# Layer norm statistics from Gram products of the rounded residual, spread back over the partitions by identity products

## The chip, the cores and the metric

The kernel runs on all 8 cores of one Trainium2 chip. Each core computes its own share, two context sequences and one latent sequence, with the same program and without talking to the others. The metric is the device time of the slowest core in microseconds (us), as a median over executions. TensorE is called PE below, VectorE DVE, ScalarE ACT, GpSimd POOL and SyncE SP.

## What is computed

Four layers of a post-norm transformer backbone. A layer mixes by windowed attention and a pooling branch, then runs a convolutional feed-forward; both results are added to the residual and layer-normed:

```python
def _layer_norm(x, g, b):
    mu = jnp.mean(xf, axis=-1, keepdims=True)
    var = jnp.mean(jnp.square(xf - mu), axis=-1, keepdims=True)
    y = (xf - mu) * lax.rsqrt(var + LN_EPS) * g + b

def _trunk_layer(...):
    h = x * (1.0 + sc1) + sh1
    q, k, v, p = _project(h, w_in)
    attn = attend(q, k, v)
    pool = _pool_mixer(p, w_pool, pool_scale)
    mix = jnp.concatenate([attn, pool], axis=-1) @ w_out
    x = _layer_norm(DEEPNORM_ALPHA * x + g1 * mix, ln1_g, ln1_b)
    h = x * (1.0 + sc2) + sh2
    ff = _conv_ffn(h, w_up, conv_w, conv_b, w_down)
    x = _layer_norm(DEEPNORM_ALPHA * x + g2 * ff, ln2_g, ln2_b)
```

The width is 1024 and a core has 1536 tokens, 512 of the context (called P) and 1024 of the latent part (S).

## The kernel before, and what sets its order

The residual xT lies with features on the partitions: 8 chunks of 128 features by 1536 tokens, in float32, in SBUF. Every engine has its program written out by hand, in order, and waits on semaphores that count events by name. The four layers run one after another. In each, stage A projects queries, keys and values, stage B does attention and pooling, proj_ln(l, 1) the output projection and the first norm, then come the 44 up tiles of the feed-forward with the first part of the down projection between them, and proj_ln(l, 2) the rest of the down projection and the second norm. So there are 8 runs of proj_ln.

A proj_ln is a loop over steps p on each of PE, DVE and ACT. Steps 0 to 23 are the 24 chunks: token block tb = p // 8 (0 is the context, 1 and 2 the latent half each) and feature chunk dc = p % 8. In step p:

- PE (L641) multiplies 8 weight tiles with 512 tokens into PSUM bank 4 + p % 4: the product of chunk p. Ahead of it, it adds chunk p - 3 to the sums (L611, L613): an all-ones 128x128 matrix times the rounded chunk, and the same matrix times the rounded squares. Each result is 128x512, with the token's sum on every partition alike, in banks 0 and 1 for blocks 0 and 2, in banks 2 and 3 for block 1.
- DVE adds the product to the residual (L1052, residual). At steps 10, 18 and 25 it makes the variance of a block (L1036). From step 12 on it normalises chunk p - 12 (LAG_N is 12): L1063 subtracts the mean and L1065 multiplies by 1/sigma, both from 128x512 tiles in SBUF.
- ACT rounds the chunk to bfloat16 (L821) and its square (L822) into one of 3 buffers each. At steps 10, 18 and 24 it makes the mean (L804) and its square (L805) from the sums, one or two steps later 1/sigma by a logarithm and an exponential (L811, L813), and from step 12 it writes chunk p - 12 as the next stage's input hT (L836, or the output L832 in the last layer).

A claim of PSUM banks by PE waits until the former user has ended. The banks of the sums end with the variance. The last two chunks' sums (last_sums) stand behind the first up tile, or in the second norm behind two projections of the next layer. In the up stage a tile takes one or two slots of two banks, in turn from the counter ctr, and its slot ends when DVE has done the convolution (L1094). POOL gates the tiles (L359), issues the weight loads into 5 ring buffers and later applies the norm's gain and bias (L367).

## Time and profile before

| | us |
|---|---|
| median of 3 runs (lowest to highest) | 2536.66 (2523.49 to 2757.84) |
| the profiled execution | 2548.37 |
| its span on the slowest core | 2546.5 |
| spans of the 8 cores in it | 2484.0 to 2546.5 |
| granted PE clock of the 8 cores | 0.924 to 0.948 of full |

Busy shares of the span on the slowest core: PE 85%, DVE 59%, ACT 47%, POOL 24%. They are averages over stages that differ: the engines take turns in setting the pace, so the page's shares only say where to look. What counts is which wait ends last in a stage, and the timeline and the chain of waits tell that.

### The profile page before, as it was taken

The page shows a single profiled execution, that of the slowest core. Times are in us where ns is not written, and L with a number is a line of the kernel's source. Part 1 is how long each engine was busy: PE and PEld are TensorE (multiplying, and loading weights), DVE is VectorE, ACT ScalarE, POOL GpSimd, SP SyncE. Part 2 cuts the span into 40 slices and gives each one's busy share as a digit, 9 for nine tenths or more (in the row PEclk, how much of TensorE's full clock was granted, in tenths as well). Part 3 has the DMA queues.
Part 4 walks back from the last instruction along what each step waited for, and adds up shares of the span by engine and source line. Part 5 has one row for each costly group of instructions (what it writes and reads, how often), then busy time and mean ns, then how long its engine had stood idle before and what let it go on. Part 6 is the DMA issues. An engine that isn't in the chain of part 4 may idle for free.

```text
span 2546.5 us, 36074 instructions; the slowest of 8 cores (2484.0 to 2546.5 us)
## 1 busy us (share of the span) xinstructions
PE 2172.5 (85%) x12218; PEld 1020.8 (40%) x12432; DVE 1504.8 (59%) x2031; ACT 1193.9 (47%) x1589; POOL 613.8 (24%) x581
## 2 busy tenths in 40 slices
PE   2778899969878889996997788997997878999895
PEld 1344344434334434443444443443443443444342
DVE  0365866327577586623757758751657657872566
ACT  1465644014657664301465766520456657550347
POOL 1020243114132024301413203530222210540220
PEclk9899888989999988898999998998999988999898
DMA  9590254256112015325622112541732101220502
GB/s 186 121 149 10 34 90 74 44 99 108 34 36 45 18 24 93 64 44 99 108 44 38 32 19 39 96 89 33 129 63 46 34 18 34 36 48 9 99 1 99
DMA packets 34129, 158.31 MB, mean 62 GB/s; under 512 B 5664, under 2 KB 11040, under 8 KB 19104
## 3 DMA queue, kind: packets, MB, share of 16 engines
q0 software_dynamic: 23120, 139.50, 32.2%
q1 hardware_dynamic: 10832, 16.49, 1.9%
q8 instruction: 106, 1.74, 0.3%
q14 instruction: 71, 0.58, 0.1%
HBM read 287.08 MB, written 8.39 MB: 116 GB/s over the span
## 4 chain that ended last, share of the span: by engine, by line
PE 66%; DVE 15%; issue 7%; DMA 5%; ACT 5%; SPq 1%; DVEq 0%; POOL 0%; another core or an unknown queue 0%; ACTq 0%; POOLq 0%
PE ps L446 36%; PE ps L658 11%; PE ps L641 7%; DVE xT L1063 4%; DVE xT L1065 3%; PE ps L587 3%; PE ps L481 2%; DVE xT L1052 2%; DMA xT<-x_in 2%; PE ps L529 2%; DMA ring<-w_up 2%; PE ps L548 1%; SPq L391 1%; PE ps L437 1%; DMA ring<-w_mod 1%
## 5 line engine op out<-in xcount | busy, mean ns | idle before, releaser
L874 ACT ACTIVATE U<-ps,vecs 128x512 f32<-128x512 f32 (+1 forms) x352 | 338.8, 988 | 855.6 <-PE ps L658 524.1
L446 PE MATMUL ps<-hT,ring 128*128 128x512 bf16 x2795 | 665.3, 399 | 42.9 <-DVE U L1094 41.5
L1092 DVE SCALAR_TENSOR_TENSOR U<-ps,vecs,U 128x510 f32<-128x510 f32 (+1 forms) x352 | 356.5, 1013 | 293.4 <-ACT U L874 293.1
L359 POOL TENSOR_TENSOR U<-U 128x512 bf16<-128x512 f32 (+1 forms) x176 | 319.3, 1814 | 714.1 <-ACT U L879 714.1
L446 PEld LDWEIGHTS ps<-hT,ring 128*128 128x128 bf16 x2816 | 285.7, 102 | 409.5 <-issue 181.3
L641 PE MATMUL ps<-U,ring 128*128 128x512 bf16 x1508 | 371.7, 390 | 20.5 <-DVE U L1094 16.9
L1094 DVE SCALAR_TENSOR_TENSOR U<-ps,vecs,U 128x510 f32<-128x510 f32 (+1 forms) x352 | 357.5, 1016 | 37.0 <-DVE U L1092 0.5
L658 PE MATMUL ps<-hT,ring 128*128 128x512 bf16 x1338 | 331.2, 399 | 48.7 <-DMA ring<-w_up 43.7
L446 PE MATMUL ps<-U,ring 128*128 128x512 bf16 x1317 | 290.6, 380 | 2.0 <-DMA ring<-w_dna 0.5
L641 PEld LDWEIGHTS ps<-U,ring 128*128 128x128 bf16 x1536 | 152.7, 100 | 207.4 <-issue 40.7
L658 PEld LDWEIGHTS ps<-hT,ring 128*128 128x128 bf16 x1408 | 140.8, 102 | 219.9 <-issue 102.1
L1052 DVE SCALAR_TENSOR_TENSOR xT<-ps,coef,xT 128x512 f32<-128x512 f32 x192 | 142.9, 748 | 123.5 <-PE ps L641 123.5
L772 ACT ACTIVATE U<-ps 128x1024 bf16<-128x1024 f32 x184 | 183.1, 1025 | 42.4 <-PE ps L529 42.2
L446 PEld LDWEIGHTS ps<-U,ring 128*128 128x128 bf16 x1344 | 131.5, 98 | 159.6 <-issue 5.0
L1108 DVE SCALAR_TENSOR_TENSOR xT<-ps,coef,xT 128x512 f32<-128x512 f32 (+1 forms) x64 | 65.1, 1017 | 218.0 <-PE ps L446 218.0
L821 ACT CAST U<-xT 128x512 bf16<-128x512 f32 x192 | 117.6, 612 | 130.5 <-DVE xT L1052 117.3
L836 ACT ACTIVATE hT<-xT,coef 128x512 bf16<-128x512 f32 x168 | 135.9, 812 | 72.0 <-DVE xT L1065 70.5
L879 ACT ACTIVATE U<-U 128x512 f32<-128x512 f32 (+1 forms) x176 | 147.1, 836 | 25.9 <-DVE U L1094 25.9
L1063 DVE TENSOR_TENSOR xT<-xT,U 128x512 f32<-128x512 f32 x192 | 131.4, 684 | 39.9 <-ACT U L813 39.9
L1065 DVE TENSOR_TENSOR xT<-xT,U 128x512 f32<-128x512 f32 x192 | 133.0, 693 | 20.4 <-DVE xT L1063 0.5
L308 POOL DMA_DIRECT2D ring<-w_mod x48 | 26.8, 562 | 451.6 <-PE ps L446 198.3
L367 POOL TENSOR_SCALAR xT<-xT,vecs 128x512 f32<-128x512 f32 x168 | 135.2, 810 | 0.9
(93 smaller groups left out, 1861.7 us busy)
## 6 DMA issues: line engine op xcount, KB each, us to landing
ring<-w_mod POOLq DMA_DIRECT2D x48, 1024.0 KB, 13.7
ring<-w_up POOLq DMA_DIRECT2D x44, 1024.0 KB, 10.9
ring<-w_dna POOLq DMA_DIRECT2D x16, 896.0 KB, 9.5
ring<-w_out POOLq DMA_DIRECT2D x8, 1024.0 KB, 9.0
ring<-w_dnb POOLq DMA_DIRECT2D x8, 1024.0 KB, 12.5
y<-xT SPq DMA_DIRECT2D x24, 256.0 KB, 2.0
ring<-w_q POOLq DMA_DIRECT2D x4, 1024.0 KB, 9.5
xT<-x_in SPq DMA_DIRECT2D x8, 512.0 KB, 57.2
```

Source lines behind the costliest of these rows:

```text
L359: e.tensor_tensor(out=mT[:, j % HALF, c0:c0 + n], in0=a_buf[:, 0:n], in1=g_buf[:, 0:n], op=ALU.mult).then_inc(S['gated'].sem, S['gated'].d ...
L446: ins = e.matmul(ps[:, 2 * s + h, :], lhs(k), rhs(k, c0 + h * 512, c0 + (h + 1) * 512), start=k == 0, stop=k == k_n - 1)
L641: ins = e.matmul(ps[:, bk, :], w[:, k, (dc % 4) * 128:(dc % 4 + 1) * 128], rhs, start=k == 0, stop=k == 7)
L658: ins = e.matmul(ps[:, bk, :], w[:, k, o + jj * 128:o + jj * 128 + 128], hT[:, k, 0:512], start=k == 0, stop=k == 7)
L772: e.activation(PT[n % 4], flat(s), AF.Exp, scale=SCALE).then_inc(S['expd'].sem, S['expd'].did((l, n)))
L874: e.activation(buf[:, 0:w], src, AF.Identity, bias=vecs[:, cbc + ch:cbc + ch + 1], scale=vecs[:, cwc + ch:cwc + ch + 1]).then_inc(S['ida'] ...
L879: e.activation(g_buf[:, 0:w], g_buf[:, 0:w], AF.Silu).then_inc(S['silu'].sem, S['silu'].did((l, j, sg)))
L1052: e.scalar_tensor_tensor(out=xv, in0=ps[:, bank(('prod',) + k)[0], :], scalar=cf(l % 2, K_G1P if which == 1 else K_G2P, cond, dc), in1=xv, ...
L1063: e.tensor_tensor(out=xv, in0=xv, in1=lnm[tb % 2], op=ALU.subtract).then_inc(S['cent'].sem, S['cent'].did(k))
L1065: e.tensor_tensor(out=xv, in0=xv, in1=lnq[tb % 2], op=ALU.mult).then_inc(S['norm'].sem, S['norm'].did(k))
L1092: e.scalar_tensor_tensor(out=tv[:, :, 1:L], in0=sv[:, :, 0:L - 1], scalar=vecs[:, c_0:c_0 + 1], in1=tv[:, :, 1:L], op0=ALU.mult, op1=ALU.a ...
L1094: e.scalar_tensor_tensor(out=tv[:, :, 0:L - 1], in0=sv[:, :, 1:L], scalar=vecs[:, c_2:c_2 + 1], in1=tv[:, :, 0:L - 1], op0=ALU.mult, op1=A ...
```

## The change

**What is computed otherwise.** For each chunk and each group b of 128 tokens, PE multiplies the rounded chunk with itself: 128 tokens as the stationary side against the same 128 tokens and one column of ones. The diagonal of the accumulated 128x128 product holds each token's sum of squares and the 129th column its sum, with the token on the partition. So ACT makes no squares any more. DVE reads the four diagonals with an identity mask and an accumulating output, makes mean and variance as 128x4 tiles, ACT makes 1/sigma of 128x4, and DVE forms mean/sigma and splits both into a bfloat16 part and its rest. PE then spreads them over the partitions: 16 products of a column repeated 128 times with the identity, into the block's own two banks. The norm is x times the first bank (L1089) minus the second (L1091), read from PSUM.

**What moves.** LAG_N is 13. The rounded chunks have 5 buffers of their own (ybf) in place of 3. The banks are now 2 and 3 for blocks 0 and 2, 0 and 1 for block 1, and they end with the norm of the block's last chunk, not with the variance. GRAM_AT puts the Gram products of chunks 16 to 18 into step 21, 19 into 22 and 20 into 23. Spreads stand ahead of the products of steps 13 and 21, and the third behind the second up tile (in the second norm behind the four query projections). ctr starts at 2 in the up stage, and stage A's banks are renamed. w_pool has one buffer.

```diff
-LAG_N = 12
+LAG_N = 13
+GRAM_AT = {p: [p - 3] for p in range(3, 19)}
+GRAM_AT.update({21: [16, 17, 18], 22: [19], 23: [20]})
...
-            def sums(l, which, p):
+            def gram(l, which, p):
                 tb, dc = p // 8, p % 8
-                s0, s1 = (0, 1) if tb % 2 == 0 else (2, 3)
+                s0 = 2 if tb % 2 == 0 else 0
                 if dc == 0:
-                    claim(('sums', l, which, tb), [s0, s1])
+                    claim(('sums', l, which, tb), [s0, s0 + 1])
...
-                e.matmul(ps[:, s0, :], ones[:], ybf[p % 3][:], start=dc == 0, stop=dc == 7)
-                e.matmul(ps[:, s1, :], ones[:], ysq[p % 3][:], start=dc == 0, stop=dc == 7)
+                for b in range(4):
+                    ins = e.matmul(ps[:, s0 + b // 2, (b % 2) * 130:(b % 2) * 130 + 129], ybf[p % 5][:, b, 0:128], ybf[p % 5][:, b, 0:129], ...)
+            def spread(l, which, tb):
+                e.wait_ge(S['split'].sem, S['split'].at((l, which, tb)))
+                for i in range(8):
+                    for part in (rm_hi, rm_lo):
+                        ins = e.matmul(ps[:, s0 + i // 4, (i % 4) * 128:(i % 4) * 128 + 128], part[:, tb % 2, i:i + 1].to_broadcast([128, 128]), identb[:], ...)
...
                 for p in range(NP):
-                    if p >= 3:
-                        sums(l, which, p - 3)
+                    for q in GRAM_AT.get(p, ()):
+                        gram(l, which, q)
+                    if p in (13, 21):
+                        spread(l, which, (p - 13) // 8)
...
-                ctr[0] = 1
+                ctr[0] = 2
...
                     if i == 0:
                         last_sums(l, 1)
+                    if i == 1:
+                        spread(l, 1, 2)
...
-            def variance(l, which, tb):
-                e.scalar_tensor_tensor(out=lnq[tb % 2], in0=ps[:, s1, :], scalar=1.0 / D, in1=lnq[tb % 2], op0=ALU.mult, op1=ALU.subtract)
-                banks.ended(('sums', l, which, tb), 'stat', k)
+            def statistics(l, which, tb):
+                for b in range(4):
+                    e.scalar_tensor_tensor(out=junk[:], in0=ps[...128 columns...], scalar=1.0 / D, in1=identb[:], op0=ALU.mult, op1=ALU.mult, accum_out=m[:, b:b + 1])
+                    e.wait_ge(S['diag'].sem, S['diag'].at(k + (b,)))
+                e.tensor_scalar(out=m[:, 4:8], in0=column, scalar1=1.0 / D, ...)
+                e.tensor_tensor(out=m[:, 8:12], in0=m[:, 4:8], in1=m[:, 4:8], op=ALU.mult)
+                e.tensor_tensor(out=m[:, 12:16], in0=m[:, 0:4], in1=m[:, 8:12], op=ALU.subtract)
+            def split(l, which, tb):
+                e.tensor_tensor(out=r[:, 4:8], in0=r[:, 0:4], in1=moment[:, tb % 2, 4:8], op=ALU.mult)
+                e.tensor_copy(rm_hi[:, tb % 2, :], r)
+                e.tensor_tensor(out=rm_lo[:, tb % 2, :], in0=r, in1=rm_hi[:, tb % 2, :], op=ALU.subtract)
...
-                e.tensor_tensor(out=xv, in0=xv, in1=lnm[tb % 2], op=ALU.subtract)
+                e.tensor_tensor(out=xv, in0=xv, in1=ps[:, s0, :], op=ALU.mult)
-                e.tensor_tensor(out=xv, in0=xv, in1=lnq[tb % 2], op=ALU.mult)
+                e.tensor_tensor(out=xv, in0=xv, in1=ps[:, s0 + 1, :], op=ALU.subtract)
+                if c == 7:
+                    banks.ended(('sums', l, which, tb), 'norm', k)
```

**First place: PE in steps 19 and 20 of proj_ln before, 20 and 21 after.** Before, L611 and L613 are the two sums and L641 the products; the first L611 waits for the variance of block 0, whose banks block 2 takes over:

```order
L641 MATMUL ps<-U,ring4 128x512 [waits resid]
L641 MATMUL ps<-U,ring4 128x512 x7
L611 MATMUL ps<-U,ones 128x512 [waits stat,ybf]
L613 MATMUL ps<-U,ones 128x512 [waits ysq]
L641 MATMUL ps<-U,ring4 128x512 [waits resid]
L641 MATMUL ps<-U,ring4 128x512 x7
L611 MATMUL ps<-U,ones 128x512 [waits ybf]
L613 MATMUL ps<-U,ones 128x512 [waits ysq]
```

After, L618 are the Gram products, L629 the spread and L661 the products:

```order
L661 MATMUL ps<-U,ring3 128x512 [waits resid]
L661 MATMUL ps<-U,ring3 128x512 x7
L618 MATMUL ps<-ybf1 128x129 [waits norm,yones,ybf]
L618 MATMUL ps<-ybf1 128x129 x3
L618 MATMUL ps<-ybf2 128x129 [waits ybf]
L618 MATMUL ps<-ybf2 128x129 x3
L618 MATMUL ps<-ybf3 128x129 [waits ybf]
L618 MATMUL ps<-ybf3 128x129 x3
L629 MATMUL ps<-identb,rm_hi 128x128 [waits split]
L629 MATMUL ps<-identb,rm_lo 128x128
```

Behind these rows come 14 more of L629 and then the product of step 21. Chunk 16's sums stood in step 19 behind a wait for the variance; now they stand in step 21 behind a wait for the norm of chunk 7, and the spread of block 1 and the product of step 21 stand behind them.

**Second place: DVE in steps 18 to 20 before, 19 to 21 after.** Before, L1052 is residual, L1036 the variance, L1063 and L1065 the norm:

```order
L1052 SCALAR_TENSOR_TENSOR xT<-ps,coef,xT 128x512 [waits prod,h0,x_ld_S2]
L1036 SCALAR_TENSOR_TENSOR U<-ps,U 128x512 [waits stata]
L1063 TENSOR_TENSOR xT<-xT,U 128x512
L1065 TENSOR_TENSOR xT<-xT,U 128x512 [waits cent]
L1052 SCALAR_TENSOR_TENSOR xT<-ps,coef,xT 128x512 [waits prod,h0,x_ld_S3]
L1063 TENSOR_TENSOR xT<-xT,U 128x512
L1065 TENSOR_TENSOR xT<-xT,U 128x512 [waits cent]
L1052 SCALAR_TENSOR_TENSOR xT<-ps,coef,xT 128x512 [waits prod,h0,x_ld_S4]
L1063 TENSOR_TENSOR xT<-xT,U 128x512 [waits stata,resid,ysq]
L1065 TENSOR_TENSOR xT<-xT,U 128x512 [waits cent]
```

After, L1077 is residual, L1058 to L1062 the split, L1089 and L1091 the norm:

```order
L1077 SCALAR_TENSOR_TENSOR xT<-ps,coef,xT 128x512 [waits prod,h0,x_ld_S3]
L1058 TENSOR_TENSOR rm<-rm,moment 128x4 [waits rstd]
L1060 CAST rm_hi<-rm 128x8 [waits diag]
L1062 TENSOR_TENSOR rm_lo<-rm,rm_hi 128x8 [waits diag]
L1089 TENSOR_TENSOR xT<-xT,ps 128x512
L1091 TENSOR_TENSOR xT<-xT,ps 128x512 [waits cent]
L1077 SCALAR_TENSOR_TENSOR xT<-ps,coef,xT 128x512 [waits prod,h0,x_ld_S4]
L1089 TENSOR_TENSOR xT<-xT,ps 128x512
L1091 TENSOR_TENSOR xT<-xT,ps 128x512 [waits cent]
L1077 SCALAR_TENSOR_TENSOR xT<-ps,coef,xT 128x512 [waits prod,h0,x_ld_S5]
L1089 TENSOR_TENSOR xT<-xT,ps 128x512 [waits spread,resid,ybf]
L1091 TENSOR_TENSOR xT<-xT,ps 128x512 [waits cent]
```

The split stands between the residual of step 19 and the norm of chunk 6 and waits for ACT. The residual of step 21 (the last L1077), which waits for the product of step 21, stands right behind the norm of chunk 7.

**Third place: PE behind the second up tile of the first norm.** Before, L658 are context tiles, here the third and the fourth, and L446 latent ones:

```order
L658 MATMUL ps<-hT,ring0 128x512 [waits r_ld0,resid]
L658 MATMUL ps<-hT,ring0 128x512 x15
L658 MATMUL ps<-hT,ring0 128x512 [waits r_ld0,stat]
L658 MATMUL ps<-hT,ring0 128x512 x15
L446 MATMUL ps<-hT,ring2 128x512 [waits r_ld2,hA,conv]
L446 MATMUL ps<-hT,ring2 128x512 x15
L446 MATMUL ps<-hT,ring2 128x512 [waits conv]
```

After, L678 and L449 are the same, and the spread of block 2 stands ahead of the first row:

```order
L678 MATMUL ps<-hT,ring0 128x512 [waits r_ld0,norm]
L678 MATMUL ps<-hT,ring0 128x512 x15
L678 MATMUL ps<-hT,ring0 128x512 [waits r_ld0,norm]
L678 MATMUL ps<-hT,ring0 128x512 x15
L449 MATMUL ps<-hT,ring2 128x512 [waits r_ld2,hA,conv]
L449 MATMUL ps<-hT,ring2 128x512 x15
L449 MATMUL ps<-hT,ring2 128x512 [waits conv]
```

The third and the fourth context tile waited for a residual and a variance; now both wait for norms, the fourth for that of the last chunk, since it takes the banks of block 2.

## Rows read from the trace of the kernel before

**Rows 1.** The page's chain that ended last: shares by engine, then by line

```profile
PE 66%; DVE 15%; issue 7%; DMA 5%; ACT 5%; SPq 1%; DVEq 0%; POOL 0%; another core or an unknown queue 0%; ACTq 0%; POOLq 0%
PE ps L446 36%; PE ps L658 11%; PE ps L641 7%; DVE xT L1063 4%; DVE xT L1065 3%; PE ps L587 3%; PE ps L481 2%; DVE xT L1052 2%; DMA xT<-x_in 2%; PE ps L529 2%; DMA ring<-w_up 2%; PE ps L548 1%; SPq L391 1%; PE ps L437 1%; DMA ring<-w_mod 1%
```

**Rows 2.** Groups by line, whole span: line, names, shape, count, busy us, mean ns, idle before

```profile
L1065 DVE TENSOR_TENSOR xT<-xT,U 128x512 f32<-128x512 f32 x192 | 133.0, 693 | 20.4 <-DVE xT L1063 0.5
...
L822 ACT ACTIVATE U<-xT 128x512 bf16<-128x512 f32 x192 | 120.0, 625 | 0.0
L821 ACT CAST U<-xT 128x512 bf16<-128x512 f32 x192 | 117.6, 612 | 130.5 <-DVE xT L1052 117.3 <-PE ps L613 13.0 <-issue 0.2
...
L983 DVE TENSOR_TENSOR U<-ps,ropeSs 128x512 f32<-128x512 f32 x40 | 27.7, 692 | 4.5 <-DVE U L981 0.5
...
L1036 DVE SCALAR_TENSOR_TENSOR U<-ps,U 128x512 f32<-128x512 f32 x24 | 16.5, 690 | 38.0 <-ACT U L805 38.0
...
L477 PE MATMUL ps<-ring,hT 128*128 128x128 bf16 x256 | 15.6, 219 | 0.0
...
L477 PEld LDWEIGHTS ps<-ring,hT 128*128 128x128 bf16 x256 | 14.7, 98 | 2.3 <-issue 2.3
...
L712 ACT ACTIVATE scT<-vecs 128x8 bf16<-128x8 f32 x2 | 0.3, 205 | 0.0
```

**Rows 3.** Timeline of PE, layer 0, first norm: start us, us, line, names, count, idle

```profile
205.48 6.34 PE L641 MATMUL ps<-U,ring 128*128 128x512 bf16 x23 [0.53 <-issue]
211.66 0.38 PE L611 MATMUL ps<-U,ones 128*128 128x512 bf16 x1
...
213.81 0.38 PE L611 MATMUL ps<-U,ones 128*128 128x512 bf16 x1
...
255.49 0.40 PE L611 MATMUL ps<-U,ones 128*128 128x512 bf16 x1 [2.07 <-ACT U L821]
...
256.40 3.24 PE L641 MATMUL ps<-U,ring 128*128 128x512 bf16 x8
...
286.85 8.76 PE L446 MATMUL ps<-hT,ring 128*128 128x512 bf16 x32 [9.95 <-DVE U L1094]
```

**Rows 4.** Timeline of DVE, the same stretch

```profile
206.16 0.16 DVE L919 TENSOR_TENSOR coef<-coef,vecs 128x8 f32<-128x8 f32 x1
206.43 0.17 DVE L921 TENSOR_TENSOR coef<-coef,modsT 128x8 f32<-128x8 f32 x1
...
214.22 0.75 DVE L1052 SCALAR_TENSOR_TENSOR xT<-ps,coef,xT 128x512 f32<-128x512 f32 x1 [1.41 <-PE ps L641]
...
236.67 0.69 DVE L1063 TENSOR_TENSOR xT<-xT,U 128x512 f32<-128x512 f32 x1 [2.21 <-ACT U L813]
...
238.08 0.74 DVE L1052 SCALAR_TENSOR_TENSOR xT<-ps,coef,xT 128x512 f32<-128x512 f32 x1
...
240.13 0.75 DVE L1052 SCALAR_TENSOR_TENSOR xT<-ps,coef,xT 128x512 f32<-128x512 f32 x1
...
283.00 0.69 DVE L1065 TENSOR_TENSOR xT<-xT,U 128x512 f32<-128x512 f32 x1
```

**Rows 5.** Timeline of PE, layer 0, second norm: its start and a later gap

```profile
640.62 1.12 PE L641 MATMUL ps<-U,ring 128*128 128x512 bf16 x4 [4.22 <-DVE U L1094]
...
692.31 0.38 PE L611 MATMUL ps<-U,ones 128*128 128x512 bf16 x1 [1.91 <-ACT U L821]
```

**Rows 6.** Timeline of POOL just before that start

```profile
638.42 1.26 POOL L359 TENSOR_TENSOR U<-U 128x512 bf16<-128x512 f32 x1 [3.88 <-ACT U L879]
```

**Rows 7.** Timeline of ACT, last norm: a table load

```profile
2493.54 1.28 ACT L811 ACT_TABLE_LOAD   x1
```

**Rows 8.** PE by windows: stretch, its length, busy us (instructions), granted clock, DMA share, GB/s

```profile
256.00:259.00 3.00, 2.98 (x8) 0.50 0.00 0
287.00:290.00 3.00, 3.00 (x8) 0.53 0.00 0
693.00:697.00 4.00, 3.40 (x16) 1.00 0.32 68
```

More of the change, by code:

```diff
@@ L172, in build_once @@
         identb = sb("identb", [128, 128], BF16)
-        ones = sb("ones", [128, 128], BF16)
+        ybf = [sb("ybf%d" % i, [128, 4, 130], BF16) for i in range(5)]
+        junk = sb("junk", [128, 128], BF16)
+        moment = sb("moment", [128, 2, 16], F32)
+        rm = sb("rm", [128, 2, 8], F32)
+        rm_hi = sb("rm_hi", [128, 2, 8], BF16)
+        rm_lo = sb("rm_lo", [128, 2, 8], BF16)
         ecf = sb("ecfs", [128, 256], F32)
@@ L703, in _ @@
                     last_sums(l, 2)
+                    spread(l, 2, 2)
         def bank(t):
@@ L796, in stage_b @@
                             banks.ended(('pm', l, g, sg, h), 'poolT', (l, g, sg))
-            def moments(l, which, tb):
-                s0 = bank(('sums', l, which, tb))[0]
-                k = (l, which, tb)
-                if tb == 2:
-                    e.wait_ge(S['norm'].sem, S['norm'].at((l, which, 0, 7)))
-                e.wait_ge(S['sums'].sem, S['sums'].at((l, which, 8 * tb + 7)))
-                e.activation(lnm[tb % 2], ps[:, s0, :], AF.Identity, scale=1.0 / D).then_inc(S['stata'].sem, S['stata'].did(k + ('mean',)))
-                e.activation(lnq[tb % 2], ps[:, s0, :], AF.Square, scale=1.0 / D).then_inc(S['stata'].sem, S['stata'].did(k + ('square',)))
@@ L895, in _ @@
         def _(e):
-            e.memset(ones[:], 1.0)
+            for y in ybf:
+                e.memset(y[:, :, 128:129], 1.0).then_inc(S['yones'].sem, S['yones'].did(0))
             for kv in range(2):
@@ L1073, in proj_ln @@
                     if p in (10, 18):
-                        variance(l, which, (p - 10) // 8)
+                        statistics(l, which, (p - 10) // 8)
+                    elif p in (11, 19):
+                        split(l, which, (p - 11) // 8)
                     if p >= LAG_N:
@@ L1077, in proj_ln @@
                     if p == NP + 1:
-                        variance(l, which, 2)
+                        statistics(l, which, 2)
+                    elif p == NP + 3:
+                        split(l, which, 2)
             def up(l, j, sg):
```

129 lines of the change are left out of this document (70 added, 59 removed).

## The prediction

> **What bounds the kernel now.** I read the page's chain first [rows 1]: PE holds 66% of it, most of that in the up tiles (L446, L658), and DVE 15%, with the two norm lines L1063 and L1065 ahead. So PE sets the pace except around the norms, and those are what the change touches. The timelines show how a norm runs. I count t from the first product, at 205.48 [rows 3].
>
> In steps 3 to 9 PE sets the pace: a step is 213.81 - 211.66 = 2.15 us [rows 3], of which the two sums take 0.43. At t = 31.2 DVE starts the first norm (236.67) and from there DVE sets it: one norm pair is 238.08 - 236.67 = 1.41 us, a whole step 240.13 - 238.08 = 2.05 [rows 4], so a residual costs 0.64. PE waits for it now and then, as at 255.49 (2.07 us idle [rows 3]). The last norm ends at t = 78.2 (283.00 + 0.69 [rows 4]), PE waits 9.95 us and starts the first latent tile at t = 81.4 (286.85 [rows 3]). ACT's work in the norm is not what ends last there. In the whole span 8 such norms run.
>
> **What PE's clock does here.** After the 9.95 us gap the granted clock is 0.53, the level of 1.2 GHz, and after the 2.07 us gap 0.50; after one of 1.91 us it is 1.00, 2.4 GHz [rows 5, 8]. Of the 8 gaps of this kind, one per norm (1.8 to 2.2 us), four were followed by a drop. At the higher clock a 512-column matmul follows the last after 0.216 us, half of the two sums' 0.43, and the last of a row shows 0.38. So 8 of them take 7 x 0.216 + 0.38 = 1.89; the 8 at 256.40 took 3.24, 1.35 more, and the 32 at 286.85 took 8.76 against 32 x 0.216, 1.85 more [rows 3]. I take 1.7 for a drop.
>
> **The change part by part, for the first norm of a layer.**
>
> Removed on ACT: 192 squares of 0.625 us and the 24-fold mean and square; on DVE 24 variances of 0.69 [rows 2]. ACT's part hides behind DVE and PE, so I count nothing for it.
>
> PE's sums. 128-column products with a load each ran at 15.6 / 256 = 0.061 us [rows 2]; I take that for the Gram products: 4 x 0.061 = 0.24 instead of 0.43. A step is 1.96. Bound from above: the 98 ns of a load each, 0.39.
>
> Statistics. The trace has no 128-wide DVE operation with an accumulated output. An 8-wide one takes 0.16, a 512-wide 0.69 [rows 2, 4]; in between, 128 wide comes to 0.29, and each waits for the one before (0.11 more, as the norm pair shows: 1.41 is 0.80 and 0.61). That is 0.40 each as the lower bound; with the accumulator's read-out as one more small dependent operation (206.43 - 206.16 = 0.27 [rows 4]) 0.67. I take the middle, near 0.55: 4 x 0.55, and three small ones at 0.27 to 0.3, 3.05 us. Split: three at 0.27, 0.8. A spread: 16 x 0.061 = 1.0.
>
> Up to the first norm. Residual 3 starts at t = 8.7 [rows 4]; with 0.2 less and 7 steps of 1.96, residual 10 starts at 22.3, the statistics run 23.0 to 26.0, residual 11 to 26.7, then ACT rounds (0.61) and makes logarithm and exponential, 0.31 each with their wait (0.205 for 8 elements [rows 2]): 27.9. Split to 28.7. PE, idle since 25.8, spreads to 29.7, makes product 13 (1.73) to 31.4, and only then DVE has residual 13 (0.41 later, as 214.22 against 213.81) and the norm at 32.5: 1.3 later than before. The 2.9 us gap brings a drop in half of the cases, 0.85: 2.15. In the second norms a table load of 1.28 [rows 7] widens the gap to 4.2, so the full 1.7: 3.0.
>
> From there on. To the end of norm 4: 1.41 + 4 x 2.05 = 9.6. Step 18: residual, statistics, norm, 5.1. Step 19: residual, 1.25 of waiting for ACT, split 0.8, norm, 4.1. Step 20: 2.05. Norm 7 ends 20.9 after norm 0 began, at t = 53.4. Then comes the **bank wait**, which weighs most: the Gram product of chunk 16 needs the banks that norm 7 frees, and the spread and product 21 stand behind it, while DVE's next operation is residual 21, which needs product 21. PE has been idle since product 20, t = 44.7. So in series: 0.72 + 1.0 + 1.73 and a certain drop of 1.7, then 0.41, together 5.5, with DVE idle. Then 3 steps (6.15), norms 11 and 12 (2.8), statistics (3.05), norms 13 and 14, split, norm 15 (5.0), 0.5 of waiting for the spread of block 2 (PE idle since the second tile, so at the lower clock), and 8 norms (11.2): 34.2 with rounding. The norm ends at 53.4 + 34.2 = 87.6 without the first drop, 88.4 with it, against 78.2: 10.2 later.
>
> Behind it. The fourth context tile now starts after the last norm and pays the drop, 16 x 0.216 + 1.85 = 5.3, where before PE waited 3.2 and paid 1.85 in the latent tile: 0.3 more. A first norm: 10.5.
>
> Second norms: 10.2 with 0.85 more for the certain drop, less what the start gains. Product 0 waited 4.22 us for the last convolution [rows 5]; the shifted slots free banks 4 and 5 earlier, but it also needs POOL's gate, which ends at 638.42 + 1.26 = 639.7 [rows 6] against 640.6: 0.8. So 10.3, and for the last norm of all the same, since its output follows DVE.
>
> **The sum:** 4 x (10.5 + 10.3) = 83 us. Against its own time, 2548.4 us, that makes 2631; the median shown is 2536.7, 12 us lower within the same kernel's scatter, so I predict **2620 us**.
>
> **A rule against the change.** A norm operation that reads one operand from PSUM took 0.692 (L983), one from SBUF alone 0.693 (L1065) [rows 2], so I charge nothing for the norm's operands in PSUM. The Trainium skill, page "VectorE: DVE Perf Modes", section on the TRN2 errata, gives the vector engine a fixed cost of 120 cycles with a PSUM source against 58 from SBUF; by it the 384 norm operations would cost about 25 us more, an estimate. The trace does not agree with it for this shape.
>
> **The rivals.**
>
> - *The norm operations cost more than row L983 shows*, since two operands swap roles and PE writes beside them. For it: nothing measured here has this form. Against: L983 has the same kinds of operands. If each cost the difference between 0.75, the residual's time [rows 4], and 0.69, 384 x 0.06 = 23: 2643. This is what the page's rule above would do here. Chance 8%.
> - *The bank wait hides.* If residual 21 did not stand in the way, or norm 7 came early enough, 8 x 5.5 = 44 falls away: 2576. For it: PE is idle by then for 8.7 us, so all else is ready. Against: the orders shown with the change, which leave DVE nothing else to do. Chance 14%.
> - *Not slower.* ACT, not DVE, was the pacer of the second half: rounding, square and output sum up to about the same 2.05 a step. Without squares and with 0.43 - 0.24 less per chunk on PE, less 3 us of spreads, a norm gains 1.8 us: 2537 - 14 = 2523. It decides as soon as split ends before product 12 does (t = 25.8, I have 28.7) and norm 7 before product 20 (44.7, I have 53.4). Against: DVE has no idle time between 238.08 and 240.13. Chance 12%, of which 4% with a gain over 2%, from PE holding the higher clock for longer.
> - The forecast has 66%.
>
> **The range.** With statistics at 0.40, no first drops: 4 x (10.5 - 1.8 - 0.85 + 10.3 - 1.8 - 1.7) = 58, 2595. With 0.67, and 98 ns for each Gram and spread product (per norm 1.5 + 2.0 + 1.7): 42 more, 2662. The 80% range takes in the second rival: 2566 to 2660. About 2% (2587 on the upper side) is what a measurement can tell from no change. Slower by more than that: 66 + 8 = 74%; within 2%: 14 + 8 = 22%; faster: 4%.
>
> **What would show it.** In the changed profile PE must show, once per norm, an idle of 8 to 9 us ended by the norm line of DVE ahead of the Gram product of chunk 16, and DVE one of about 5 us ended by PE right behind, at residual 21. The norms' end should lie at t = 88. The statistics should show as groups of about 2.2 and 0.8 us. ACT should lose the 120 us of its squares [rows 2] with nothing gained for the span. The forecast is wrong if these waits are short, if the four masked reads take over 3 us, or if the granted clock in the up tiles differs from before, which alone moves the span: it was 2484.0 on one core and 2546.5 on another in the same execution.

## The result, and the profile after

The changed kernel took 2567.47 us (median of 4 runs, 2567.02 to 2580.67). Every ratio leaves out the executions in which the cores of a die ran markedly longer at a lower clock than the others, here 2757.84 and 2664.05 of the kernel before. The kernel before ran at 2523.49 and 2536.66 in the others. The ratio is 1.016, 95% interval [1.0089, 1.0232]. So the change makes the kernel slower, though this comparison leaves open whether by more than 2%. The time lies inside the range of 2566 to 2660, at its very lower end and 53 us below the 2620 forecast.

The page of the profiled execution (span 2579.1 us): busy time by engine, the chain that ended last, and the groups of the new lines with their idle time.

```profile
PE 2144.9 (83%) x12975; PEld 1059.5 (41%) x13200; DVE 1537.9 (60%) x2347; ACT 1053.9 (41%) x1349; POOL 612.9 (24%) x581
...
PE 66%; DVE 17%; issue 7%; DMA 5%; ACT 2%; SPq 1%; DVEq 1%; POOL 1%; another core or an unknown queue 0%; ACTq 0%; POOLq 0%
...
L1077 DVE SCALAR_TENSOR_TENSOR xT<-ps,coef,xT 128x512 f32<-128x512 f32 x192 | 143.7, 749 | 179.8 <-PE ps L661 178.7
...
L1091 DVE TENSOR_TENSOR xT<-xT,ps 128x512 f32<-128x512 f32 x192 | 132.0, 687 | 21.4 <-DVE xT L1089 1.8
...
L618 PE MATMUL ps<-ybf 128*128 128x129 bf16 x768 | 77.7, 233 | 65.5 <-DVE xT L1091 64.0
```

Against [rows 1] DVE's share of the chain rose from 15% to 17% and ACT's fell from 5% to 2%. The Gram line L618 shows a wait that has no counterpart before: 64.0 us for DVE's norm line, 8.0 in each of the 8 norms. It is the bank wait. Below, "norm 7" stands for the normalisation of chunk 7, as in the prediction.

The timeline of DVE through the first norm of layer 1 on the slowest core, whose product 0 starts at 855.69. L1077 is the residual, L1089 and L1091 the norm, L1046 the masked read, L1058 to L1062 the split.

```profile
881.79 0.16 DVE L1058 TENSOR_TENSOR rm<-rm,moment 128x4 f32<-128x4 f32 x1 [1.36 <-ACT rm L826]
882.06 0.17 DVE L1060 CAST rm_hi<-rm 128x8 bf16<-128x8 f32 x1
882.33 0.17 DVE L1062 TENSOR_TENSOR rm_lo<-rm,rm_hi 128x8 bf16<-128x8 f32 x1
...
885.60 0.75 DVE L1077 SCALAR_TENSOR_TENSOR xT<-ps,coef,xT 128x512 f32<-128x512 f32 x1 [2.33 <-PE ps L661]
886.27 0.68 DVE L1089 TENSOR_TENSOR xT<-xT,ps 128x512 f32<-128x512 f32 x1
...
896.51 0.28 DVE L1046 SCALAR_TENSOR_TENSOR junk<-ps,identb 128x128 bf16<-128x128 f32 x1
896.72 0.08 DVE L1046 DVE_READ_ACCUMULATOR junk<-ps,identb 128x1 f32 x1
896.91 0.29 DVE L1046 SCALAR_TENSOR_TENSOR junk<-ps,identb 128x128 bf16<-128x128 f32 x1
...
898.73 0.68 DVE L1089 TENSOR_TENSOR xT<-xT,ps 128x512 f32<-128x512 f32 x1
...
905.68 0.69 DVE L1091 TENSOR_TENSOR xT<-xT,ps 128x512 f32<-128x512 f32 x1
912.64 0.75 DVE L1077 SCALAR_TENSOR_TENSOR xT<-ps,coef,xT 128x512 f32<-128x512 f32 x1 [6.27 <-PE ps L661]
...
939.24 0.69 DVE L1091 TENSOR_TENSOR xT<-xT,ps 128x512 f32<-128x512 f32 x1
```

And PE in the same norm (L618 Gram, L629 spread, L661 product, L678 context tile), then two of its windows behind the gap (stretch, length, busy us, granted clock, DMA share, GB/s):

```profile
876.34 0.40 PE L618 MATMUL ps<-ybf 128*128 128x129 bf16 x4
...
878.30 0.40 PE L618 MATMUL ps<-ybf 128*128 128x129 bf16 x4
...
893.34 5.34 PE L661 MATMUL ps<-U,ring 128*128 128x512 bf16 x24
906.73 1.46 PE L618 MATMUL ps<-ybf 128*128 128x129 bf16 x12 [8.05 <-DVE xT L1091]
...
910.11 2.35 PE L661 MATMUL ps<-U,ring 128*128 128x512 bf16 x7 [0.22 <-issue]
...
940.07 6.34 PE L678 MATMUL ps<-hT,ring 128*128 128x512 bf16 x16 [6.11 <-DVE xT L1091]
```

```profile
909.00:911.00 2.00, 1.78 (x12) 0.50 0.00 0
...
913.00:915.00 2.00, 2.00 (x14) 1.00 0.00 0
```

A step is 878.30 - 876.34 = 1.96 us. Norm 0 starts at t = 886.27 - 855.69 = 30.6, norm 7 ends at 50.7, PE is idle for 8.05 us and then DVE for 6.27, and the norm ends at 84.2. Statistics take 898.73 - 896.51 = 2.22 us: four masked reads, 0.40 to 0.41 from one to the next, and three small operations, 0.6. In the 8 norms of this core DVE's idle at residual 21 is 5.28 to 6.89 us.

**Where the time lies.** The slowest core says little here, since cores of one execution differ in clock. So beside each ratio I give two readings that scatter less: the span of the lowest core of an execution, as a median over the executions, and the sum of the 8 norms in the trace of such a core. Between the cores of one execution that sum differs by 4 to 10 us, so the table of the experiments has its mean over the 8 cores too. A norm is counted from the start of its first product to the end of its last normalise operation; "between" is all from a norm's end to the next norm's first product. Cores 7 of before and 1 of after:

| | first product | 8 norms | between | span |
|---|---|---|---|---|
| before | 206.8 | 633.1 | 1640.8 | 2484.0 |
| after | 208.8 | 702.6 | 1638.3 | 2553.0 |

All of the 69 us lies in the norms, 69.5 of it, or 8.7 us a norm; the single norms lose between 7.8 and 10.2. On the slowest cores, 2546.5 against 2579.1, the spans differ by only 33 us, though their norms differ by 66; the difference lies in the clock between them:

```profile
core 4 of [0, 1, 2, 3, 4, 5, 6, 7], span 2546.5 us
...
300.00:400.00 100.00, 99.29 (x491) 0.81 0.40 66
400.00:470.00 70.00, 69.37 (x359) 0.85 0.59 96
```

```profile
core 7 of [0, 1, 2, 3, 4, 5, 6, 7], span 2484.0 us
...
300.00:400.00 100.00, 100.00 (x607) 1.00 0.47 85
400.00:470.00 70.00, 70.00 (x383) 1.00 0.38 68
```

These are PE's windows in the first up stage, before the change: stretch, length, busy us, granted clock, DMA share and GB/s. One core had 0.81 where another of the same die had 1.00, for the same work. Cores 2 to 5 had such a stretch, the other four had none. In after only cores 6 and 7 had one (0.80). Where the expectations below speak of an undisturbed core, they mean one without such a stretch.

### The profile page after: what moved, and what is told of

Its sections match the earlier page's. It is cut to its first block, busy times and chain, and to the rows that moved or that the text cites. A ratio compares the mean times of both kernels' runs of the same rounds, so it can differ in the third digit from the quotient of the medians.

```text
span 2579.1 us, 37698 instructions; the slowest of 8 cores (2553.0 to 2579.1 us)
## 1 busy us (share of the span) xinstructions
PE 2144.9 (83%) x12975; PEld 1059.5 (41%) x13200; DVE 1537.9 (60%) x2347; ACT 1053.9 (41%) x1349; POOL 612.9 (24%) x581
## 4 chain that ended last, share of the span: by engine, by line
PE 66%; DVE 17%; issue 7%; DMA 5%; ACT 2%; SPq 1%; DVEq 1%; POOL 1%; another core or an unknown queue 0%; ACTq 0%; POOLq 0%
PE ps L449 34%; PE ps L678 11%; PE ps L661 8%; DVE xT L1089 4%; DVE xT L1091 3%; PE ps L592 3%; PE ps L484 2%; DVE xT L1077 2%; PE ps L534 2%; DMA xT<-x_in 2%; DMA ring<-w_up 2%; SPq L394 1%; PE ps L553 1%; PE ps L440 1%; PE ps L629 1%
## 5 line engine op out<-in xcount | busy, mean ns | idle before, releaser
L449 PE MATMUL ps<-hT,ring 128*128 128x512 bf16 x2785 | 630.2, 384 | 1.8
L449 PEld LDWEIGHTS ps<-hT,ring 128*128 128x128 bf16 x2816 | 278.2, 99 | 340.9 <-issue 40.1
L678 PE MATMUL ps<-hT,ring 128*128 128x512 bf16 x1345 | 342.3, 407 | 75.3 <-DMA ring<-w_up 44.3
L661 PE MATMUL ps<-U,ring 128*128 128x512 bf16 x1489 | 366.5, 391 | 20.0 <-POOL U L362 14.2
L449 PE MATMUL ps<-U,ring 128*128 128x512 bf16 x1316 | 289.6, 379 | 3.0 <-DMA ring<-w_dna 1.6
L1077 DVE SCALAR_TENSOR_TENSOR xT<-ps,coef,xT 128x512 f32<-128x512 f32 x192 | 143.7, 749 | 179.8 <-PE ps L661 178.7
L678 PEld LDWEIGHTS ps<-hT,ring 128*128 128x128 bf16 x1408 | 142.2, 103 | 252.6 <-issue 130.4
L661 PEld LDWEIGHTS ps<-U,ring 128*128 128x128 bf16 x1536 | 148.3, 101 | 173.4 <-issue 42.7
L833 ACT CAST ybf<-xT 128x512 bf16<-128x512 f32 x192 | 117.9, 614 | 247.9 <-DVE xT L1077 245.3
L449 PEld LDWEIGHTS ps<-U,ring 128*128 128x128 bf16 x1344 | 131.1, 98 | 159.9 <-issue 2.6
L1091 DVE TENSOR_TENSOR xT<-xT,ps 128x512 f32<-128x512 f32 x192 | 132.0, 687 | 21.4 <-DVE xT L1089 1.8
L618 PE MATMUL ps<-ybf 128*128 128x129 bf16 x768 | 77.7, 233 | 65.5 <-DVE xT L1091 64.0
## 6 DMA issues: line engine op xcount, KB each, us to landing
ring<-w_mod POOLq DMA_DIRECT2D x48, 1024.0 KB, 13.8
ring<-w_dnb POOLq DMA_DIRECT2D x8, 1024.0 KB, 11.7
```

What stands on the lines that cost most here:

```text
L449: ins = e.matmul(ps[:, 2 * s + h, :], lhs(k), rhs(k, c0 + h * 512, c0 + (h + 1) * 512), start=k == 0, stop=k == k_n - 1)
L661: ins = e.matmul(ps[:, bk, :], w[:, k, (dc % 4) * 128:(dc % 4 + 1) * 128], rhs, start=k == 0, stop=k == 7)
L678: ins = e.matmul(ps[:, bk, :], w[:, k, o + jj * 128:o + jj * 128 + 128], hT[:, k, 0:512], start=k == 0, stop=k == 7)
L1077: e.scalar_tensor_tensor(out=xv, in0=ps[:, bank(('prod',) + k)[0], :], scalar=cf(l % 2, K_G1P if which == 1 else K_G2P, cond, dc), in1=xv, ...
L1091: e.tensor_tensor(out=xv, in0=xv, in1=ps[:, s0 + 1, :], op=ALU.subtract).then_inc(S['norm'].sem, S['norm'].did(k))
```

## The experiments

The ratio is to the kernel before, which ran on the same chip as each set. The last column is the mean over the 8 cores.

| run | edit to the changed kernel | ratio, 95% interval | lowest core | 8 norms | mean |
|---|---|---|---|---|---|
| before | | 1 | 2481 to 2484 | 633.1 | 633.0 |
| after | | 1.016 [1.0089, 1.0232] | 2551.1 | 702.6 | 701.8 |
| e9 | none, once more | 1.0255 [1.0193, 1.0316] | 2553.6 | 696.8 | 702.1 |
| e1 | products 21 to 23 first | 1.0136 [1.0110, 1.0162] | 2513.4 | 666.6 | 667.0 |
| e2 | product 13 first | 1.0134 [1.0070, 1.0197] | 2529.3 | 678.6 | 678.8 |
| e3 | layer-0 bank | 1.0172 [1.0150, 1.0194] | 2550.0 | 702.5 | 704.0 |
| e4 | one masked read of four | 1.0080 [1.0028, 1.0132] | 2513.1 | 658.8 | 661.6 |
| e5 | (before, banks held) | 1.0148 [1.0066, 1.0231] | 2513.7 | 665.0 | 665.4 |
| e6 | squares back | 1.0330 [1.0310, 1.0350] | 2564.6 | 708.7 | 711.0 |
| e7 | both orders and the bank | 0.9966 [0.9950, 0.9982] | 2474.8 | 626.9 | 629.5 |
| e8 | e7 and column sums | 0.9856 [0.9827, 0.9885] | 2448.2 | 597.1 | 597.4 |
| e10 | column sums alone | 1.0103 [1.0043, 1.0164] | 2515.0 | 666.4 | 667.8 |
| e11 | e8, all one step sooner | 1.0037 [0.9992, 1.0082] | 2496.9 | 650.9 | 654.0 |
| e12 | e8, rstd first | 0.9787 [0.9688, 0.9885] | 2436.5 | 588.3 | 586.3 |

Where in a norm the time goes, in us, as the mean over 8 norms and 8 cores: from product 0 to the start of norm 0, from there to the end of norm 7, of norm 15 and of norm 23.

| run | to norm 0 | to the end of norm 7 | of norm 15 | of norm 23 | sum |
|---|---|---|---|---|---|
| before | 32.3 | 19.0 | 15.4 | 12.4 | 79.1 |
| after | 33.5 | 20.3 | 22.4 | 11.6 | 87.7 |
| e1 | 33.6 | 20.3 | 18.0 | 11.5 | 83.4 |
| e2 | 30.5 | 20.5 | 22.1 | 11.7 | 84.9 |
| e4 | 31.8 | 19.0 | 20.6 | 11.4 | 82.7 |
| e5 | 32.4 | 19.1 | 20.4 | 11.2 | 83.2 |
| e7 | 30.5 | 20.5 | 16.0 | 11.7 | 78.7 |
| e8 | 29.6 | 19.4 | 14.3 | 11.4 | 74.7 |
| e11 | 33.2 | 20.4 | 14.4 | 13.8 | 81.7 |
| e12 | 28.9 | 18.3 | 14.3 | 11.8 | 73.3 |

Of the 8.6 us that a norm loses by the change, 7.0 lie between the ends of norm 7 and norm 15, where the bank wait stands.

### The bank wait taken away

```diff
-GRAM_AT.update({21: [16, 17, 18], 22: [19], 23: [20]})
...
-                gram(l, which, NP - 3)
+                for q in range(16, NP - 2):
+                    gram(l, which, q)
```

> The changed kernel with products 21, 22 and 23 of each norm issued ahead of Grams 16 to 18 (which wait for normalisation 7), so that these products, 3 x 1.73 us, fill the 8.05 us that TensorE idles there. Theory A (VectorE's 6.27 us wait at residual 21 is what the held banks cost): that wait vanishes or shrinks below 1 us, each norm ends 5 to 6 us sooner, 8 norms give 40 to 48 us, so about 2525 us against 2567. Theory B (from residual 21 on something else holds VectorE as much, statistics 2 waiting for Gram 23, say): the wait only moves down by a few steps and the time stays within 10 us of 2567. Under both TensorE still idles a few us ahead of Gram 16.

Measured: 38 us less on the lowest cores, 35 in the norms, 4.4 each, all of it between norm 7 and norm 15. Theory A holds, a little under its figure. Of the 6.27 us at residual 21, 2.16 are left here (0.94 to 2.23 in other norms):

```profile
874.27 0.75 DVE L1077 SCALAR_TENSOR_TENSOR xT<-ps,coef,xT 128x512 f32<-128x512 f32 x1 [2.16 <-PE ps L660]
```

because in this version product 21 still stands behind the second spread, which waits for the split:

```profile
868.82 0.26 PE L628 MATMUL ps<-identb,rm_hi 128*128 128x128 bf16 x1 [4.40 <-DVE rm_lo L1062]
```

### The first spread

```diff
-                    if p in (13, 21):
+                    if p in (14, 21):
                         spread(l, which, (p - 13) // 8)
```

> The changed kernel with product 13 issued ahead of the first spread instead of behind it. Theory A (normalisation 0 waits for split, spread, product 13 and residual 13 in a row): normalisation 0 starts 1.7 to 2.4 us sooner, and since VectorE sets the pace from there, normalisation 7, Gram 16 and the norm's end come sooner by as much: 14 to 19 us over 8 norms. Theory B (the norm's end hangs on what follows the held banks alone): the gain is eaten by a longer wait at residual 21 and is under 5 us. TensorE's idle of 2.0 to 3.4 us ahead of the spread should fall to 0.3 to 1.7 us.

Measured: 22 us less on the lowest cores, 23 in the norms. DVE makes residuals 12 and 13 in a row and goes straight into norm 0, where it waited 2.33 us for product 13 before:

```profile
851.75 1.41 DVE L1077 SCALAR_TENSOR_TENSOR xT<-ps,coef,xT 128x512 f32<-128x512 f32 x2
853.18 0.69 DVE L1089 TENSOR_TENSOR xT<-xT,ps 128x512 f32<-128x512 f32 x1
```

Norm 0 starts 3.0 us sooner and the norm ends 2.8 us sooner, so nearly all of the gain reaches the norm's end, which theory B denied.

### The layer-0 bank

```diff
-                claim(('proj', l, K_P), [4])
+                kb = 4 if l else 3
+                claim(('proj', l, K_P), [kb])
```

> The changed kernel with the context's K projection of layer 0 alone written to bank 3 again, which nobody holds, instead of bank 4, whose head copy ScalarE makes only after it scaled the whole input. Theory A (that bank costs the start of layer 0 about 3.3 us): TensorE's 20.02 us wait ahead of that projection is gone, the first norm's first product comes 3 to 4 us sooner than 210.67, and the time falls by about 3 us of 2567. Theory B (ScalarE's scaling sets the pace there whatever the bank): no change at the first product.

Measured: 1 us at the lowest cores, no more than the scatter. The first product comes at 208.4, as a median over the 8 cores, against 210.7 in after and 210.0 to 211.3 in e1, e2 and e4, which ran on the same chip and keep bank 4. On another chip it comes at 210.1 in e7, with this edit, and at 211.8 in e6, without it. The wait ahead of that projection is gone, but the next one takes its place, 21.32 us ahead of the latent tiles, behind the same ScalarE work:

```profile
64.79 1.67 PE L509 MATMUL ps<-hT,ring 128*128 128x512 bf16 x7
87.79 4.47 PE L484 MATMUL ps<-hT,ring 128*128 128x512 bf16 x12 [21.32 <-ACT U L748]
```

So neither theory holds as it stood: the first product does move, by 1 to 3 us where theory A had 3 to 4 and theory B nothing.

### Statistics

```diff
-                for b in range(4):
+                for b in range(1):
                     e.scalar_tensor_tensor(out=junk[:], ...
```

> The changed kernel with one masked read in each statistics group instead of four; the variance of the other three token blocks is computed from a constant, so this part of the computation is left out. It removes 3 x 0.41 = 1.23 us from VectorE in each of 3 groups a norm. Theory A (VectorE is the bound from normalisation 0 on, and before it statistics 0 delays the split and so the spread): all three groups count, 3.7 us a norm, about 29 us of 2567. Theory B (statistics 0 and 1 are hidden in VectorE's waits at the spread and at residual 21, and only group 2 is on the path): 1.2 us a norm, 10 us.

Measured: 38 us less on the lowest cores, 40 in the norms, more than theory A's 29: all three groups lie on DVE's chain, and something comes on top. Part of it is the clock. PE's gap ahead of the first spread of a second norm shrank from 3.40 to 2.36 us. Behind the longer gap, in the changed kernel, product 13 ran at the lower clock (PE's window, then its row):

```profile
653.00:657.00 4.00, 4.00 (x19) 0.57 0.01 4
```

```profile
653.18 3.55 PE L661 MATMUL ps<-U,ring 128*128 128x512 bf16 x8
```

and behind the shorter one, in e4, at the full clock:

```profile
646.00:650.00 4.00, 3.95 (x27) 1.00 0.03 6
```

One pair of rows is not a rule, though. Over all 8 cores product 13 took over 2.4 us, where at the full clock it takes 1.89 at most, in 15 of the 32 first norms and 23 of the 32 second ones of the changed kernel, and in none and 8 of them in e4. Norm 0 starts 1.7 us sooner, of which the reads account for 1.2; the remaining 0.5 us a norm is what I put down to the clock, 4 us in 8 norms. The other 7 us stay open.

### The held banks under the old sums

```diff
-LAG_N = 12
+LAG_N = 13
+GRAM_AT = {p: [p - 3] for p in range(3, 19)}
+GRAM_AT.update({21: [16, 17, 18], 22: [19], 23: [20]})
...
-                banks.ended(('sums', l, which, tb), 'stat', k)
+                if tb > 0:
+                    banks.ended(('sums', l, which, tb), 'stat', k)
...
+                if c == 7 and tb == 0:
+                    banks.ended(('sums', l, which, tb), 'norm', k)
```

> The kernel before with one part of the change alone: its sums and its statistics as they were, but the first token block's two sum banks count as held until normalisation 7, so that sums 16 to 18 are issued at step 21 (five ybf and ysq buffers instead of three) and each normalisation comes one step later (LAG_N 13). Theory A (half of the loss is the held banks and the later step, whatever computes the sums): TensorE idles 5 to 8 us ahead of sums 16, VectorE 4 to 6 us at residual 21, each norm ends 4 to 6 us later, and the spans of undisturbed cores rise from about 2481 us by 30 to 48 us. Theory B (the held banks cost only together with the longer statistics, which push normalisation 7 past the point where the cover ends): under 2 us a norm, under 15 us.

Measured: 30 to 32 us more than the kernel before, 4.1 a norm. PE, then DVE, in its first norm of layer 1:

```profile
868.70 0.58 PE L614 MATMUL ps<-U,ones 128*128 128x512 bf16 x1 [6.30 <-DVE xT L1069]
```

```profile
873.60 0.75 DVE L1056 SCALAR_TENSOR_TENSOR xT<-ps,coef,xT 128x512 f32<-128x512 f32 x1 [5.15 <-PE ps L644]
```

The bank rule with its order costs this much with ones-matrix sums, squares and all else as before. The edit also normalises one step later, but norm 0 starts and norm 7 ends as in the kernel before (32.4 and 19.1 against 32.3 and 19.0); the whole loss, 5.0 us less 1.2 in the last block, lies behind norm 7. It isn't the Gram products that lose the time, but where the banks' end puts them in PE's queue.

### ScalarE's squares

```diff
                 e.copy(ybf[p % 5][:, :, 0:128], xT[...])
+                e.activation(ysq[p % 5], xT[:, dc, tb * 512:(tb + 1) * 512], AF.Square)
```

> The changed kernel with ScalarE's 192 squares put back (into buffers that nobody reads, but whose end normalisation waits for). Theory A (the 120 us of squares that the change took from ScalarE were hidden, ScalarE being 41% busy): nothing, within 5 us of 2567. Theory B (ScalarE's shorter chain residual, copy, square is on the path at the last Grams and at each normalisation 0): 0.6 us at each of 3 blocks, up to 15 us slower.

Measured: 13 us more on the lowest cores and 9 in the norms, where every core of e6 (708.7 to 714.2) lies above every core of after (696.0 to 705.7); the other 4 us lie outside the norms and stay open. That is theory B's side, though at another place. DVE's wait for ScalarE at the splits, ahead of rm = r * mean over all 24 groups, in the changed kernel and in e6:

```profile
L1058 DVE TENSOR_TENSOR rm<-rm,moment 128x4 f32<-128x4 f32 x24 | 3.8, 160 | 27.7 <-ACT rm L826 27.7
```

```profile
L1062 DVE TENSOR_TENSOR rm<-rm,moment 128x4 f32<-128x4 f32 x24 | 3.8, 160 | 35.8 <-ACT rm L829 35.8
```

8.1 us more, 0.5 at each of two splits a norm: ScalarE takes 1/sigma only behind the rounding (and here the square) of step 11 or 19, and DVE stands in order behind it.

### Both orders together

The edits of e1 and e3, with both spreads one product later (steps 14 and 22).

> The changed kernel with both orders mended together (product 13 ahead of the first spread, products 21 to 23 ahead of Grams 16 to 18) and the layer-0 bank. The spans of undisturbed cores fell from about 2551 us by 39 us for the products 21 to 23 and by 22 us for product 13, each alone. Theory A (the two gaps lie one behind the other on VectorE's chain): the gains add, about 60 us, lowest cores at 2490 to 2495 us, still 10 to 14 us above those of the kernel before (2481), which the statistics' 0.41 us reads account for. Theory B (they share a cover: with normalisation 7 sooner, the wait at residual 21 was already smaller): 45 us or less, 2505 us.

Measured: 2474.8, 76 us less than after and 7 to 9 less than before. The gains add, and 16 us come on top of their sum of 60. The one edit that none of e1, e2 and e3 has is the second spread behind product 21. DVE no longer waits at residual 21, where e1 still showed up to 2.2 us, and the stretch from norm 7 to norm 15 takes 16.0 us against 18.0 in e1, 16 us in 8 norms. I take this for the reason, though it wasn't tried alone. Against the kernel before, norm 0 now starts 1.8 us sooner; DVE with its longer statistics takes 2.1 us longer from there to the end of norm 15 and 0.7 less behind it.

### Column sums

```diff
+                for b in range(8):
+                    y = ysq[p % 5][:, b * 128:b * 128 + 128] if b < 4 else ybf[p % 5][:, b - 4, 0:128]
+                    ins = e.matmul(ps[:, s0, 2 * b:2 * b + 2], y, ones[:], ...)
...
-                    e.scalar_tensor_tensor(out=junk[:], ...  (x4)
+                e.tensor_scalar(out=m[:, 0:8], in0=column, scalar1=1.0 / D, ...)
```

> As the run with both orders mended, but the masked reads are gone: ScalarE squares again, and eight products of a 128x128 piece of square or rounded value against a 128x2 matrix of ones give both sums as columns, so the statistics are three small VectorE operations (about 0.8 us instead of 2.3). Theory A (VectorE's time in the norm is what remains above the kernel before): 1.5 us less in each of 24 groups, 36 us, lowest cores at about 2455 us, below 2481. Theory B (TensorE's eight loads a step, about 0.45 us against 0.24 for the Gram, set the pace of the first ten steps): the gain shrinks by up to 0.2 x 10 steps x 8 norms = 16 us, to about 2471.

> The changed kernel with only its statistics replaced: ScalarE squares again, eight products against a 128x2 matrix of ones give both sums as columns, and no masked read is left; both orders stay as they were. Theory A (all three statistics groups lie on VectorE's chain, as three of four masked reads did with 43 us over 8 norms on an undisturbed core): 4 masked reads of about 0.4 us, 3 groups, 8 norms are 39 us, lowest cores at 2508 to 2515 us against 2551. Theory B (ScalarE's squares, which cost some 10 us when put back alone, and TensorE's extra 0.2 us a step are on the path here, since TensorE sets the pace of steps 0 to 12): a gain of 15 to 25 us, lowest cores at 2526 to 2536.

Measured: with both orders mended 27 us less than e7 (32 in the norms), alone 36 us less than after. In e10 theory A is right (39 expected, 36 found). In e8 neither price is quite: TensorE's step did not grow at all, 809.77 - 807.84 = 1.93 us, since 8 loads with 2 columns each take 0.2 us together:

```profile
807.84 0.24 PE L622 MATMUL ps<-ones,U 128*128 128x2 bf16 x4
807.95 0.24 PE L622 MATMUL ps<-ones,ybf 128*128 128x2 bf16 x4
808.05 1.89 PE L665 MATMUL ps<-U,ring 128*128 128x512 bf16 x8
809.77 0.24 PE L622 MATMUL ps<-ones,U 128*128 128x2 bf16 x4
```

What it gives back is the longer wait for ScalarE at the splits, 1.88 us as in e6 (3.31 at the first split of second norms).

### One step sooner, and rstd first

```diff
-LAG_N = 13
+LAG_N = 12
-GRAM_AT = {p: [p - 3] for p in range(3, 19)}
+GRAM_AT = {p: [p - 2] for p in range(2, 18)}
```

> The kernel with column sums and both orders mended, and in it sums two steps behind their product instead of three, statistics and split one step sooner, the spread ahead of product 13 and LAG_N 12. Theory A (VectorE is full from normalisation 0 to the norm's end, so the norm ends as much sooner as normalisation 0 starts): one step, 2.1 us a norm, 17 us, lowest cores at about 2431 us against 2448. Theory B (sums two steps behind make TensorE wait for ScalarE's square in each of steps 2 to 12): 0.3 us x 11 steps a norm take 3.3 us back, and it ends no sooner than 2448.

Measured: 49 us slower than e8, theory B and far beyond its price. The sums wait for ScalarE's square in most steps, and norm 0 starts 3.6 us later than in e8, not 2 sooner:

```profile
844.50 0.24 PE L624 MATMUL ps<-ones,U 128*128 128x2 bf16 x4 [0.29 <-ACT U L841]
```

I had priced only the idle that these rows show. The spread also stands in front of product 13 again, at a cost that e2 had already measured, and the last block loses 2.4 us a norm: DVE, a step ahead now, waits there for the spread of block 2, where e8 has no such wait in most norms.

```profile
883.65 0.69 DVE L1093 TENSOR_TENSOR xT<-xT,ps 128x512 f32<-128x512 f32 x1 [2.26 <-PE ps L635]
```

The last run mends ScalarE's order instead:

```diff
+                    if p in (11, 19):
+                        rstd(l, which, (p - 11) // 8)
                     if p < NP:
                         round_in(l, which, p)
-                    if p in (11, 19):
-                        rstd(l, which, (p - 11) // 8)
```

> The kernel with column sums and both orders mended (lowest cores at 2448 us), with ScalarE's logarithm and exponential for token blocks 0 and 1 issued ahead of step 11's and 19's copy and square instead of behind them. In its trace VectorE waits 1.88 us at each of these two splits for ScalarE, which is then 1.2 us into copy and square. Theory A (these waits are on VectorE's chain): 1.0 to 1.2 us less at the splits; at the first the spread still waits for product 13 (0.1 to 0.3 us of gain at most), at the second all of it counts, so 1.0 to 1.4 us a norm, 8 to 11 us in all, lowest cores at about 2438 us. Theory B (the square of step 11 or 19 comes later by as much and its sums hold TensorE, or the split's time is cover for something else): within 3 us of 2448.

Measured: 12 us less than e8, theory A. In first norms the first split waits no more (1.38 us in second norms), the second 0.84 us:

```profile
824.28 0.16 DVE L1060 TENSOR_TENSOR rm<-rm,moment 128x4 f32<-128x4 f32 x1
...
842.68 0.16 DVE L1060 TENSOR_TENSOR rm<-rm,moment 128x4 f32<-128x4 f32 x1 [0.84 <-ACT rm L831]
```

This version is faster than the kernel before, by 2.1% with an interval of 1.2 to 3.1% (0.9787 [0.9688, 0.9885], from two executions of e12) and by 1.8% on the lowest cores (2436.5 against 2481.4). It is about 4.5% faster than the changed one on lowest cores (2436.5 against 2551.1).

### The changed kernel again

> The changed kernel itself, once more, beside the kernel before on one chip. In the first comparison the kernel before had cores at 2521 to 2546 us next to cores at 2484, with the granted clock at 0.81 in one stretch, while nearly all cores of the changed kernel were at 2550 to 2566. Theory A (that stretch comes with the chip and the moment, not with the kernel, and the change costs 69 us on a core of full grant): wherever the kernel before runs at 2496 to 2500 us the changed one runs at 2566 to 2568, a ratio of 1.028. Theory B (the changed kernel's idles spare it that stretch, and this is worth some 28 us to it): the kernel before stays at 2520 or above and the ratio at 1.016 to 1.018.

Measured: 7 of the 17 executions of the kernel before lay at 2496 to 2501 us and four at 2522 to 2525, four of the changed kernel at 2568 to 2572. Against the first group after is 1.028 times as long, which is theory A; with both groups the ratio is 1.0255. In each of the four at 2522 to 2525 two neighbouring cores have the long spans, at a mean clock of 0.933 to 0.938 against 0.945 to 0.954 on the others; that they had the stretch is my reading, for no trace shows them. That the changed kernel's idles spare it the stretch, theory B, fits badly with e2, which keeps its bank wait: two of its cores had 0.80 and 0.81 from 300 to 400 us. What decides whether a pair of cores gets the stretch stays open: it came and went between executions of one kernel on one chip.

## Why the prediction was right, and where it was not

**The mechanism.** The bank wait was right, and is shown from both sides: e1 takes it away and wins 35 us in the norms, e5 puts it into the kernel before and loses 32. The profile shows it where it was announced: PE idle 8.05 us ahead of the Gram product of chunk 16 (8.7 forecast), DVE idle 6.27 at residual 21 (5.5 forecast). The drop of the clock behind the gap was there: 0.50 in the spread and in most of product 21. The rival that the bank wait hides is out, and so is the one by which the kernel isn't slower.

**The sum.** 83 us were forecast, 69 came on a core without the stretch at 0.81. The term that was mis-sized is the statistics: 3.05 us, from 0.55 for a masked read; measured 2.22, with 0.41 from one read to the next. That was the lower bound of the range, 0.40. The accumulator's read-out is a row of its own of 0.08 us; with it the next read still starts after 0.41. 0.83 us less in 3 groups and 8 norms is 20 us; residual 21 waited 0.8 us longer than said, 6 us in all. 83 - 20 + 6 = 69. The table by stretches bears this out: a norm loses 8.6 us, and the forecast was 10.5 and 10.3.

**The base.** The larger miss is what the sum was added to. The step "2548.4 us, that makes 2631" put it on a core that ran the up stage at 0.81, the one with the span of 2546.5, and the median 2536.7 most likely carries the same. The changed kernel mostly ran without that stretch, 2567. Without it on either side it is 2498 to 2568, 70 us. So 39 of the 53 us missed are the base and 14 the sum. The text named this as what could make it wrong, but gave it no term and no width downwards: the result stands 1.5 us inside the lower bound. That it stands inside at all is in part luck, for the bound was set there for the second rival, which did not come true.

**ACT.** "I count nothing for it" leaves the sum as it is, since its path to the split was reckoned without a square. The reason given, that ACT's part hides, was wrong for both kernels. In the changed one the squares cost 13 us of the span (e6), about 8 of them in DVE's wait at the split. And in the kernel before DVE already waits for ACT in order, 38.0 us ahead of the variances [rows 2] and 39.9 ahead of the first norm operation of each block, which waits for 1/sigma:

```profile
L1063 DVE TENSOR_TENSOR xT<-xT,U 128x512 f32<-128x512 f32 x192 | 131.4, 684 | 39.9 <-ACT U L813 39.9
```

The changed kernel has 27.7 us of such waits at the splits in place of these 78. What the kernel before would gain without its squares wasn't run.

**The start of the norm.** Norm 0 was put at t = 32.5 for first norms; it started at 30.6 here (32.5 to 33.2 on core 1), since the shorter statistics bring the split forward and the clock drops in some norms only; the gap ahead of the spread was 2.0 us in first norms and 3.40 in second ones (2.9 and 4.2 forecast). The drop came in 15 of 32 first norms, half of them as forecast, and in 23 of 32 second ones, where it was taken for certain. What the text treated as a fixed 1.3 to 3.0 us was an order: e2 starts norm 0 3.0 us sooner by letting product 13 pass the spread.

**Layer 0's start.** The renamed banks weren't costed. The K projection waited 20.02 us for a head copy in after, but e3 shows that only 1 to 3 us of the first product hang on it, and 1 us of the span.

**The norm's operands in PSUM.** L1091 took 0.687 us with an operand in PSUM, L1065 0.693 from SBUF [rows 2], so the charge of nothing was right, and the rival with 0.06 us each is out. By the rule of the Trainium skill, page "VectorE: DVE Perf Modes", section on the TRN2 errata, the PSUM source would have shown as some 25 us, an estimate; the trace of after disagrees with it too, for 128x512 float32 operations.

**Behind the norm.** The stages between the norms lost 2.5 us in sum, where the forecast had 0.3 us a first norm more; cores of one execution differ by as much there, so neither is shown. The start gain of 0.8 us in second norms can't be told apart in it, but the wait itself was 3.54 us in the first second norm, ended by POOL's gate, 4.22 before [rows 5], 0.7 less.
